# Router logits read ahead of the weight splits, scaling on ScalarE, and no drain behind the recurrence heads' outputs

## The diff under test

- In `hgrn_heads` the drain of TensorE after a head's output and its semaphore are gone; ScalarE waits for the count that the seventh state matmul raises.
- In `route` VectorE no longer splits two expert tiles and scales X into MERGED ahead of reading the logits. It clears CHOICET[:, 1] there. The first split's low part follows the first `choose`, the second one the two `gather` steps. ScalarE makes the first high part before its exponential, the second behind it, and then the scaling, for which VectorE waits ahead of the expert loop.
- The YE buffers are not cleared any more.
- The fillers go from 20 to 11 and from 13 to 8 matmuls.

```diff
@@ -464,7 +464,6 @@
         hg_decay_ready = sem("hgrn_decay_ready")
         kv_copied = sem("kv_copied")
         hg_scaled = sem("hgrn_scaled")
-        hg_out = sem("hgrn_out_full")
         hg_out_read = sem("hgrn_out_read")
         gathered = sem("gathered")
         gathered_high = sem("gathered_high_ready")
@@ -1068,7 +1067,6 @@
                                               start=False, stop=True, tile_position=(0, HG_PAIR * r),
                                               skip_group_check=True)
                         mm.then_inc(state_used, 1)
-                    pe.drain().then_inc(hg_out, 1)
 
                 def start_head(n):
                     if c.of("hg_scores"):
@@ -1157,7 +1155,7 @@
                             mm = nc.tensor.matmul(PS[:, t, 0:16], HT[xp][:, k, t * P:(t + 1) * P], RTR[:, k, :],
                                                   start=k == 0 and xp == 0, stop=k == KD - 1 and xp == 1)
                 mm.then_inc(pe_to_dve, 1)
-                keep_busy(20, 2)
+                keep_busy(11, 2)
                 pe.wait_ge(dve_to_pe, c.add("dve_to_pe"))
                 nc.tensor.matmul(PS[:, 1, 0:8], C("strict")[:, 0:P], ROUTE[:, 0, 1, 0:8], start=True, stop=True)
                 nc.tensor.matmul(PS[:, 1, 8:16], C("ones"), ROUTE[:, 0, 1, 0:8], start=True, stop=False)
@@ -1168,7 +1166,7 @@
 
             def experts(st):
                 pe.drain().then_inc(choice_turned, 1)
-                keep_busy(13, 2)
+                keep_busy(8, 2)
 
                 def gather(m, kk, bank=5):
 
@@ -1559,7 +1557,7 @@
                     nc.scalar.activation(KV[:, n % 2, 4:7], PS[:, 2:5, P:2 * P], ACT.Copy).then_inc(kv_copied, 1)
 
                 def take_output(n):
-                    act.wait_ge(hg_out, c.add("hg_out"))
+                    act.wait_ge(state_used, c.of("state") + (n + 1) * 7)
                     nc.scalar.activation(YH[:, :, n * P:(n + 1) * P],
                                          PS[:, 6, 0:S].rearrange("p (t d) -> p t d", t=T),
                                          ACT.Copy).then_inc(hg_out_read, 1)
@@ -1618,11 +1616,12 @@
                 act.dma_start(ROUTER, a["moe_router_2"][0].rearrange("(k p) e -> p k e", p=P)).then_inc(router_in, 16)
                 copy_turned(st["turned"], range(4))
                 load_rows(st["load"])
-                for n in range(SPLIT - 1):
-                    high_part(STATIC + n, st["expert_tiles"][n])
+                high_part(STATIC, st["expert_tiles"][0])
                 enter(st)
                 act.wait_ge(dve_to_act, c.add("dve_to_act"))
                 nc.scalar.activation(ROUTE[:, :, 2, 0:8], ROUTE[:, :, 2, 0:8], ACT.Exp).then_inc(act_to_dve, 1)
+                high_part(STATIC + 1, st["expert_tiles"][1])
+                nc.scalar.activation(MERGED[:], X[:], ACT.Copy, scale=ALPHA).then_inc(act_to_dve, 1)
 
             def experts(st):
                 def gather(m, kk, bank=5):
@@ -2448,9 +2447,7 @@
                 layer_norm(st["ln"], router_parts)
                 low_turned(st["turned"], [2, 3])
                 enter(st)
-                for n in range(SPLIT - 1):
-                    low_part(STATIC + n, st["expert_tiles"][n])
-                v.tensor_scalar(MERGED[:], X[:], ALPHA, None, ALU.mult)
+                v.tensor_scalar(CHOICET[:, 1].rearrange("p t s -> p (t s)"), CONST[:, 0:T * P], 0.0, None, ALU.mult)
                 dve.wait_ge(pe_to_dve, c.add("pe_to_dve"))
                 v.tensor_reduce(L, PS[:, 0:T, 0:16].rearrange("p t (i e) -> p t e i", i=2), AX, ALU.add)
                 dve.drain()
@@ -2498,9 +2495,6 @@
             def experts(st):
                 dve.drain().then_inc(xh_ready, 2)
                 dve.drain().then_inc(spread_read, 1)
-                for part in YE:
-                    v.tensor_scalar(part.rearrange("p b c -> p (b c)"), MERGED[:, 0], 0.0, None, ALU.mult)
-                v.tensor_scalar(CHOICET[:, 1].rearrange("p t s -> p (t s)"), MERGED[:, 0, 0:T * P], 0.0, None, ALU.mult)
                 dve.drain().then_inc(down_read, 1)
 
                 def choose(m):
@@ -2527,8 +2521,11 @@
                                            op0=ALU.mult, op1=ALU.add).then_inc(spread_read, 1)
 
                 choose(0)
+                low_part(STATIC, st["tiles"][0])
                 gather(0, 0)
                 gather(0, 1, bank=6)
+                low_part(STATIC + 1, st["tiles"][1])
+                dve.wait_ge(act_to_dve, c.add("act_to_dve"))
                 passes = dve.value_load(NPASS[0:1, 0:1], min_val=1, max_val=T)
                 with dve.Fori(0, passes) as i:
                     for e in range(N_EXPERTS):
```

## The program it belongs to

```python
def hgrn2_scan(q, log_f, k, v):          # 8 heads, 128 x 128 state
    ...
    def step(state, inp):
        q_n, ks_n, v_n, d_n = inp
        o = jnp.einsum('bthd,bhdv->bthv', q_n, state)
        state = d_n[..., None] * state + jnp.einsum('bshd,bshv->bhdv', ks_n, v_n)
        return state, o
    ...
    return (o_intra + jnp.moveaxis(o_inter, 0, 1)).reshape(B, S, H, DV)

def moe_swiglu(h2, w_router, w_gate, w_up, w_down):   # 8 experts, 2 per token, width 3584
    logits = (h2 @ w_router).astype(jnp.float32)
    top_logits, top_idx = lax.top_k(logits, TOP_K)
    top_w = jax.nn.softmax(top_logits, axis=-1)
    ...
    hid = jax.nn.silu(lax.ragged_dot(xs, w_gate, sizes)) * lax.ragged_dot(xs, w_up, sizes)
    y = lax.ragged_dot(hid, w_down, sizes)
    y = y * top_w.reshape(-1)[order][:, None].astype(y.dtype)
    return jnp.zeros_like(h2).at[tok].add(y.astype(h2.dtype))

# last layer
ff = moe_swiglu(...)
h = layer_norm((DN_ALPHA * h + ff).astype(h.dtype), ln_ffn_g[layer], ln_ffn_b[layer])
```

## The kernel as it stood

| | before |
|---|---|
| median of 3 runs | 3169.03 us (3163.51 to 3169.76) |
| the profiled execution | 3161.97 us, span 3160.2 us |
| TensorE (PE) busy | 3077.3 us, 97% |
| VectorE (DVE) busy | 2292.5 us, 73% |
| ScalarE (ACT) busy | 1754.5 us, 56% |
| HBM read | 693.73 MB, mean 220 GB/s over the span |
| routing, logits to first gather | 2120.7 to 2136.9 us |
| experts | from 2136.9 us on |

### Profiler output for the unedited kernel

One profiled execution on the slowest core, in us unless ns is written; L12 is line 12 of the kernel. 1 busy time (PEld: TensorE's weight loads), 2 busy tenths in 40 slices (PEclk: granted clock), 3 DMA queues, 4 the chain that ended last, 5 costly groups with the idle time before them and its releaser, 6 DMA issues.

```text
span 3160.2 us, 38693 instructions
## 1 busy us (share of the span) xinstructions
PE 3077.3 (97%) x15266; PEld 2525.8 (80%) x15266; DVE 2292.5 (73%) x2365; ACT 1754.5 (56%) x1657; POOL 46.2 (1%) x28
## 2 busy tenths in 40 slices
PE   8999999999999999999999999999999999999998
PEld 7877887877888888778888877787888888888886
DVE  7887556887655755676446576767888888888888
ACT  4565445465444345464333454636777777777775
POOL 0000000100000000000000000000000000000000
PEclk9999999999999999999999999999999999999999
DMA  7434555443555545335545553339999999999997
GB/s 249 142 126 159 190 181 177 152 134 134 178 190 166 189 163 171 109 132 175 196 162 173 177 170 108 133 107 332 352 359 346 354 366 345 356 365 343 366 344 256
DMA packets 351091, 697.29 MB, mean 221 GB/s; under 512 B 12224, under 2 KB 17216, under 8 KB 350784
## 3 DMA queue, kind: packets, MB, share of 16 engines
q1 hardware_dynamic: 347024, 687.75, 63.2%
q10 hardware_dynamic: 3888, 7.07, 0.6%
HBM read 693.73 MB, written 1.05 MB: 220 GB/s over the span
## 4 chain that ended last, share of the span: by engine, by line
PE 78%; DVE 10%; ACT 4%; DMA 3%; DVEq 3%; issue 2%; PEld 0%; POOL 0%; ACTq 0%; PEldq 0%
PE banks L666 23%; PE banks L668 23%; PE banks L667 23%; DVE weights_low L1688 4%; ACT weights_high L1271 2%; DMA weights_raw<-in_moe_w_down_dram 1%; DMA weights_raw<-in_moe_w_up_dram 1%; PE banks L1182 1%; PE banks L779 1%; PE banks L713 1%; PE banks L804 1%; PE banks L1231 1%; PE banks L1115 1%; PE banks L860 1%; DVEq L2514 1%
## 5 line engine op out<-in xcount | busy, mean ns | idle before, releaser
L1688 DVE TENSOR_TENSOR weights_low<-weights_raw,weights_high 128x2048 fp32r<-128x2048 f32 (+1 forms) x658 | 1489.3, 2269 | 504.8 <-ACT weights_high L1271 500.2
L1271 ACT ACTIVATE weights_high<-weights_raw 128x2048 fp32r<-128x2048 f32 (+1 forms) x658 | 1247.5, 1899 | 533.6 <-PE banks L668 454.6
L666 PE MATMUL banks<-weights_high,h_transposed_high 128*128 128x512 f32 x2784 | 1104.4, 397 | 15.9 <-DVE weights_low L1688 5.6
L668 PE MATMUL banks<-weights_high,h_transposed_low 128*128 128x512 f32 x2784 | 1082.3, 389 | 0.0
L667 PE MATMUL banks<-weights_low,h_transposed_high 128*128 128x512 f32 x2784 | 1081.3, 388 | 0.0
L666 PEld LDWEIGHTS banks<-weights_high,h_transposed_high 128*128 128x128 f32 x2784 | 524.4, 188 | 138.3 <-DVE weights_low L1688 14.8
L668 PEld LDWEIGHTS banks<-weights_high,h_transposed_low 128*128 128x128 f32 x2784 | 524.0, 188 | 109.7
L667 PEld LDWEIGHTS banks<-weights_low,h_transposed_high 128*128 128x128 f32 x2784 | 524.9, 189 | 101.5 <-issue 1.0
L666 PE MATMUL banks<-weights_high,y_transposed_high 128*128 128x512 f32 x1000 | 396.1, 396 | 3.4 <-DVE y_transposed_low L1805 1.5
L668 PE MATMUL banks<-weights_high,y_transposed_low 128*128 128x512 f32 x1000 | 390.4, 390 | 0.0
L667 PE MATMUL banks<-weights_low,y_transposed_high 128*128 128x512 f32 x1000 | 389.9, 390 | 0.0
(11 more groups left out here) (328 smaller groups left out, 2264.9 us busy)
## 6 DMA issues: line engine op xcount, KB each, us to landing
weights_raw<-in_w_in_dram SPq DMA_DIRECT2D x152, 1024.0 KB, 5.0
weights_raw<-in_moe_w_gate_dram SPq DMA_DIRECT2D x114, 1024.0 KB, 6.4
weights_raw<-in_moe_w_up_dram SPq DMA_DIRECT2D x112, 1024.0 KB, 6.0
weights_raw<-in_moe_w_down_dram SPq DMA_DIRECT2D x112, 1024.0 KB, 6.4
weights_raw<-in_w_up_dram SPq DMA_DIRECT2D x32, 1024.0 KB, 5.3
weights_raw<-in_w_down_dram SPq DMA_DIRECT2D x32, 1024.0 KB, 5.0
weights_raw<-in_ffn_w_gate_dram SPq DMA_DIRECT2D x10, 1024.0 KB, 5.0
weights_raw<-in_ffn_w_up_dram SPq DMA_DIRECT2D x10, 1024.0 KB, 5.1
```

The source lines that it names most:

```text
L666: nc.tensor.matmul(out_of[t], lhs(0, k, t), high[:, k], start=begin, stop=False)
L668: mm = nc.tensor.matmul(out_of[t], lhs(1, k, t), high[:, k], start=False, stop=end)
L1271: nc.scalar.activation(tile_view(WH, h % SPLIT, tile), tile_view(raw, h % RAW, tile), ACT.Copy).then_inc(high_ready, 1)
L1688: v.tensor_tensor(tile_view(WL, h % SPLIT, tile), tile_view(raw, h % RAW, tile), tile_view(WH, h % SPLIT, tile).bitcast(F32), ALU.subtract ...
```

## A guess before measuring

It took VectorE to bound the routing, TensorE with its drains the recurrence heads, and TensorE the experts. Routing 5.4, less 0.5 in the experts, plus 4.0 from the drains made 8.9 us off 3169.0: 3160 us, range 3153 to 3167.

## On the chip

The edit hardly moved the run time (-0.31%).

| | before | after |
|---|---|---|
| median of 10 runs, taken in turns on one chip | 3167.43 us (3163.51 to 3169.76) | 3156.1 us (3149.0 to 3162.79, and one of 3335.36) |
| ratio | | 0.9969, 95% interval 0.9959 to 0.9978 |
| the profiled execution | 3161.97 us, span 3160.2 us | 3154.83 us, span 3153.0 us |
| TensorE busy | 3077.3 us | 3073.3 us |

One execution after, of 3335.36 us with a mean clock of 0.88, was disturbed and is left out of the ratio. By the ratio the change takes off 9.8 us (0.0031 x 3167.43), between 7.0 and 13.0 by the interval; the two medians lie 11.3 us apart.

The account below looks back on a forecast made before the run.

Parts of the forecast that it names:

- VectorE bound the routing: Routing: VectorE, held by two splits of 4.50 us and a scaling of 1.22, would read the logits 5.1 us earlier.
- The fillers: Routing: the first filler's 22 records take an estimated 3.5 us, up to 4; the second's 16 take 1.9 us.
- the term of 5.4 us: Routing: the gather starts at about 2131.5 us instead of 2136.9, 5.4 us gained.
- The splits behind the choice: Routing: the two splits, moved beside TensorE's gather, should not hold the first expert tile.
- The experts keep the gain: Experts: TensorE, busy 124.80 of 125 us, sets the pace; the gain stays, less perhaps 0.5 us for later loads.
- The drains: Recurrence heads: without the drains, about 2 us return in each of two layers, 4 us.
- The feared way to slower: Routing and later: half clock lasts and returns, 8 more expert loads late, 3177 us; over 0.2% slower has chance 0.04.

## Review

### Why the prediction was right, with one term of it mis-sized

The forecast was 3160 us, 8.9 less than 3169.0, by three terms: 5.4 us in the routing, 0.5 lost at the first expert tiles, 4.0 by the drains. Measured were 3156.1 us, inside the range of 3153 to 3167, against 3167.43 in the same series: by the ratio 9.8 us less (7.0 to 13.0). Of the 3.9 us by which the forecast time is off, 1.6 are the base, which was 3169.03 in its first three runs.

**The main cause** is two waits taken off the path. VectorE read the router logits late, behind 5.7 us of other work, and a drain stopped TensorE behind most heads' outputs. With only the routing changed (the early read, the scaling on ScalarE, shorter fillers, no clearing of the YE buffers) the kernel gained 5.1 us (2.2 to 7.9). With only the drains gone it gained 4.4 (1.3 to 7.6). The sum, 9.5, agrees with the whole change's 9.8 within these intervals.

**VectorE bound the routing: right.** It was foreseen that VectorE reads the logits 5.1 us earlier, since 4.5 us of splitting and a scaling of 1.2 us stood ahead of the read. TensorE waited for what follows from the read: 1.77 us in front of the slot counts, behind its filler. Read behind the first logits matmul, it came after 5.0, 3.9 and 3.8 us in three executions with the new routing, against 8.8 before: 3.8 to 5.0 us. With the old order put back and all else left changed it came after 9.0 us, TensorE stood idle for 3.99 us and the routing (to the start of the seventh expert low part) took 37.6 us, like before's 36.4 and 37.8; with the early read it took 33.0, 31.5 and 30.5. Some 2.3 us of those 37.6 are half clock behind the idle time. That this order carries the routing's gain rests on these traces; the timed ratios with the old order and without it, 0.9980 and 0.9969, have overlapping intervals.

**The fillers: right that they had to shrink, mis-sized in one execution.** The first filler of 22 records was put at 3.5 to 4 us, from a mean of 0.16 us a record that mixed both clocks. It took 2.70 us at full clock (0.12 a record), 4.14 with part of it at half, and 4.72 at half throughout (0.21 a record). I had assumed that the clock would fall where it fell before. In the first profile of the change it fell earlier, within the logits matmuls, stayed at 0.50 through the filler, and the gather started 12.5 us behind the first logits matmul instead of the foreseen 10.8; in the other two it was 10.9 and 10.0. So the term of 5.4 us came out as 3.7 in one execution and as 5.3 and 6.3 in two, against before's first profile. The Trainium skill (TensorE: Matmul & The Clock Gate, Part 1) says that the array's clock has two levels, 1.2 and 2.4 GHz, and that one kernel measures different numbers of slow matmuls from run to run. By that rule, the trace agrees: 22 filler records at three lengths in three executions of the same filler code. With fillers of the old length, VectorE was as early, but TensorE left a filler of 6.31 us only at 2119.29 us and the gather started after 14.0 us: 2.2 us sooner than before's 16.3, where the short fillers gave 3.7 to 6.3.

**The splits behind the choice: right in the sum, not in the detail.** They were not to hold the first expert tile, and they did not; of the second nothing had been said. It waited 0.65 us for its low part and the third 0.53, where before only the third waited, 1.16 us. From the gather to the seventh low part it took 20.2 and 20.1 us before and 20.4 to 20.5 with the new routing, so some 0.3 us were lost where 0.5 had been allowed for later expert loads.

**The experts keep the gain: right as far as these runs can tell, but the reason given for it is not shown.** The reason was that TensorE sets the pace there, busy for 124.80 of 125 us. In the second execution of the same kernel it was busy for only 123.48 us of the same stretch, and the DMA share is about 0.98 over the experts of every profile, so the transfers may set the pace as well. ScalarE's waits for them rose from 60 us to 98 between the first profiles before and after, while the experts took 5.0 us longer; but the kernel before, run again, had 97 us of such waits. Three profiles with the old routing have 984.3, 988.3 and 996.4 us, four with the new one 988.3 to 990.8. The length differs by up to 12 us under the same routing, and the means are 0.3 us apart. That the timed kernel gained 5.1 us by the routing alone, with 3.5 to 5.9 us gained in the routing itself, also says that most of it is kept. What makes single executions differ stays open; the profile shows fewer GB/s at the same DMA share (349 against 356), not why.

**The drains: right.** Foreseen were 4 us, as six gaps of 0.33 us in front of TensorE's next work in each layer. The heads became about 2.0 us shorter in each layer, from 40.6 or 40.7 to 38.7, in every profile without the drains, and in the one with the drains put back they were 40.6. No other engine took over: most heads follow the last after 5.63 us instead of 6.00, and TensorE has no such gap left.

**The feared way to slower did not come.** It was the half clock lasting through the gather and returning in later stages, with late loads, at 3177 us, a time that was given without a sum. In the profile of the changed kernel the clock was at half for 6.8 us in the routing, back at 1.00 before the gather, and at 1.00 through the experts.

### What to carry to other kernels

Order an engine's queue by who waits for each result. Work of several microseconds that nobody waits for yet, ahead of a read of 0.2 us on which three engines depend, held that read back by 3.8 to 5.0 us here; behind the read, it cost some 0.3 us. Filler matmuls are cut to the wait that they cover: too long, they become the path (the gather 14.0 instead of 10.0 to 12.5 us behind the logits), too short, TensorE stands idle (3.99 us with the old order, and the work behind it ran at half clock). A drain in TensorE's queue that only signals another engine can go where the last matmul's own count says the same, worth 2.0 us for eight heads here. And a gain of 10 us in 3160 is not to be read from one pair of profiles, when a stage whose code is the same differs by 4.0 us between two executions of one kernel, and by 12 us between kernels with the same routing.

### What the hardware showed unexpectedly

- The granted clock fell to 0.50 during the logits matmuls (16 columns each) or in the filler right behind them in seven of eight profiles, although TensorE was busy for 2.00 of 2.00 us in the windows from the logits up to the fall. In the profile of the routing change alone it stayed at 1.00. The cause stays open.
- The drain cost TensorE more than the gap behind it: four of the seven steps from head to head shortened by 0.37 or 0.38 us, the gap was 0.33.
- The experts, from the seventh tile of 1 MB to the last of 336, took 984.3 to 996.4 us in eight executions. Over a stretch of 480 us of two of them, 349 and 356 GB/s stand at the same DMA share of 0.99.
